# Modulation in plain fp32 on four column groups of TensorE, the first norm prepared beside it, and the scan's decay rows brought by DMA

## The edit

The modulation keeps its weights in plain fp32. A piece is 128 rows by 2048 columns; its four quarters of 512 columns are multiplied by the same two columns of conditions into partitions 0, 32, 64 and 96 and four banks of PSUM, on four groups of 32 columns of TensorE. There is no split. Stream, gains, shifts, squares and roots of the first norm are moved into this stage. In the scan the cumulated rows go to DRAM and come back spread over 128 partitions, one DMA for each of 32 units into eight buffers; GpSimd adds the mask; ScalarE takes the exponential in place. The mask copies in bf16 and the preparation of the rows by VectorE are gone. In the grouped attention the products with the values write all 128 partitions, head after head, and the results are taken singly and later in the loop. Not shown: removed lines of the modulation (above), the guard `if not prepared` around the norm's other preparations, and the constant `sel`, which is no longer an input.

```diff
--- before.py
+++ after.py
@@ -166,78 +166,129 @@
         def _(dve):
             dve.memset(pad, 0.0).then_inc(zeroed, 1)
-            dve.tensor_copy(k.identb.bitcast(BF16), k.ident)
-            negb = k.negb.bitcast(BF16).rearrange("p (g t l) -> p g t l", g=2, t=NT)
-            for g, col in enumerate((C_NEGF, C_NEGB)):
-                for t in range(NT):
-                    dve.tensor_copy(negb[:, g, t, :], k.const[:, col:col + P])
...
+def norm_views(k, scratch, mod):
...
+def modulation_stage(k):
     nc, io = k.nc, k.io
...
+    CH, J, I = 512, 4, 2 * MOD // 2048
+    slots = [k.rw[:, 8 * D + a * 2048:8 * D + (a + 1) * 2048] for a in range(6)]
+    slots += [k.xt_r[:, a * 2048:(a + 1) * 2048] for a in range(3)]
+    R = len(slots)
+    cond_in, cond_T, silu_ok = k.sem("cond_in"), k.sem("cond_T"), k.sem("cond_silu")
+    w_in = [k.sem(f"mod_w_in{a}") for a in range(R)]
+    used, taken, bias_in = k.sem("mod_w_used"), k.sem("mod_rows_taken"), k.sem("mod_bias_in")
+    stored = [k.sem(f"mod_rows_out{i}") for i in range(I)]
+    stream_in, gains_in, gain_ready = k.sem("stream_in"), k.sem("gains_in"), k.sem("gain_ready")
+    squared, root = k.sem("squared"), k.sem("root")
+    gains, shifts, g, _, junk, stat = norm_views(k, k.rw[:, 0:8 * D], True)
+    c_rows = k.misc[0:16, 64:64 + P]
+    c_cols = k.misc[:, 64 + P:64 + P + 16]
+    rows = [k.r23[32 * j:32 * j + 2, 0:I * CH] for j in range(J)]
+    pieces = [(i, kk) for i in range(I) for kk in range(KD)]
     with k.stage() as block:
         @block.sync
         def _(sp):
+            def load(c):
+                i, kk = pieces[c]
+                layer, col = divmod(i * 2048, MOD)
+                sp.dma_start(slots[c % R], io["w_mod"][layer][kk * P:(kk + 1) * P, col:col + 2048])\
+                    .then_inc(w_in[c % R], 16)
+            def store(i):
+                sp.wait_ge(taken, J * (i + 1))
+                for j in range(J):
+                    at = (i * J + j) * CH
+                    sp.dma_start(k.mods[:, at:at + CH], rows[j][:, i * CH:(i + 1) * CH]).then_inc(stored[i], 16)
             sp.dma_start(c_rows[0:8, :], io["c"].rearrange("a (k p) -> (a k) p", p=P)).then_inc(cond_in, 16)
             sp.dma_start(c_rows[8:16, :], io["c_ctx"].rearrange("(k p) -> k p", p=P)).then_inc(cond_in, 16)
...
+            for c in range(4):
+                load(c)
+            bias = io["b_mod"].rearrange("a l -> (a l)").rearrange("(i j n) -> j i n", j=J, n=CH)
+            for j in range(J):
+                for cond in range(2):
+                    sp.dma_start(rows[j][cond:cond + 1, :].rearrange("a (i n) -> a i n", n=CH), bias[j:j + 1])\
+                        .then_inc(bias_in, 16)
+            for c in range(4, len(pieces)):
+                if c >= R:
+                    sp.wait_ge(used, J * (c - R + 1))
+                load(c)
+                if c == KD + R:
+                    store(0)
+                    sp.dma_start(k.h[:, 0:LT, :], io["x"][0].rearrange("(t p) d -> p t d", p=P)).then_inc(stream_in, 16)
+                    sp.dma_start(k.h[:, LT:NT, :], io["ctx"][0].rearrange("(t p) d -> p t d", p=P)).then_inc(stream_in, 16)
+                if c == 2 * KD + R:
+                    store(1)
+                    sp.wait_ge(stored[0], 16 * J)
+                    sp.dma_start(g, io["norm1_g"][0:1, :].to_broadcast([P, D])).then_inc(gains_in, 16)
+                    for cond in range(2):
+                        sp.dma_start(gains[:, cond, :], k.mod_row(cond, 0, 1)).then_inc(gains_in, 16)
+                        sp.dma_start(shifts[:, cond, :], k.mod_row(cond, 0, 0)).then_inc(gains_in, 16)
+                if c == 3 * KD + R:
+                    store(2)
+            for i in range(3, I):
+                store(i)
+            for i in range(1, I):
+                sp.wait_ge(stored[i], 16 * J)
         @block.tensor
         def _(pe):
             pe.wait_ge(cond_in, 32)
             pe.transpose(k.ps[:, 7, 0:16], c_rows, k.ident[0:16, 0:16]).then_inc(cond_T, 1)
+            pe.wait_ge(silu_ok, 1)
+            for c, (i, kk) in enumerate(pieces):
+                pe.wait_ge(w_in[c % R], 16 * (c // R + 1))
+                if i >= 2 and kk == 0:
+                    pe.wait_ge(taken, J * (i - 1))
+                for j in range(J):
+                    pe.matmul(k.ps[32 * j:32 * j + 2, i % 2 * J + j, :], c_cols[:, kk:16:8],
+                              slots[c % R][:, j * CH:(j + 1) * CH], start=(kk == 0), stop=(kk == KD - 1)).then_inc(used, 1)
         @block.scalar
         def _(act):
             act.wait_ge(cond_T, 1)
             act.activation(c_cols, k.ps[:, 7, 0:16], ACT.Silu).then_inc(silu_ok, 1)
...
+            act.wait_ge(stream_in, 32)
+            link = Chain(act, squared)
+            for t in range(NT):
+                link(act.activation(junk, k.h[:, t, :], ACT.Square, accum_out=stat[:, 0, t:t + 1]))
+            act.activation(stat[:, 1, :], stat[:, 0, :], ACT.Sqrt, bias=k.eps, scale=1.0 / D).then_inc(root, 1)
         @block.vector
         def _(dve):
...
+            dve.wait_ge(bias_in, 16 * 2 * J)
+            for i in range(I):
+                dve.wait_ge(used, J * KD * (i + 1))
+                for j in range(J):
+                    part = rows[j][:, i * CH:(i + 1) * CH]
+                    dve.tensor_tensor(part, k.ps[32 * j:32 * j + 2, i % 2 * J + j, :], part, ALU.add).then_inc(taken, 1)
+                if i == I - 2:
+                    dve.wait_ge(root, 1)
+                    dve.reciprocal(stat[:, 2, :], stat[:, 1, :])
+                    dve.wait_ge(gains_in, 16 * 5)
+                    for cond in range(2):
+                        dve.scalar_tensor_tensor(out=gains[:, cond, :], in0=gains[:, cond, :], scalar=1.0, in1=g,
+                                                 op0=ALU.add, op1=ALU.mult).then_inc(gain_ready, 1)
 
 
@@ -285,10 +331,11 @@
 
         @block.scalar
         def _(act):
-            link = Chain(act, squared)
-            for i, t in enumerate(tiles):
-                link(act.activation(junk, src(t), ACT.Square, accum_out=stat[:, 0, i:i + 1]))
-            act.activation(stat[:, 1, 0:T], stat[:, 0, 0:T], ACT.Sqrt, bias=k.eps, scale=1.0 / D).then_inc(root, 1)
+            if not prepared:
+                link = Chain(act, squared)
+                for i, t in enumerate(tiles):
+                    link(act.activation(junk, src(t), ACT.Square, accum_out=stat[:, 0, i:i + 1]))
+                act.activation(stat[:, 1, 0:T], stat[:, 0, 0:T], ACT.Sqrt, bias=k.eps, scale=1.0 / D).then_inc(root, 1)
             if turning:
                 for i, t in enumerate(tiles):
...
@@ -580,10 +628,12 @@
     v["conv"] = part(2 * CONV_W).rearrange("p (s n) -> p s n", s=2)
     v["btok"] = part(NT * 256).rearrange("p (t n) -> p t n", t=NT)
     sel_at = at
-    v["sel"] = part(16 * P)[0:SEL_ROWS, :]
+    spare_at = at
+    part(16 * P)
     cb_at = at
-    v["cb"] = part(2 * TOK).rearrange("p (g n) -> p g n", g=2)
-    v["decay"] = part(4 * TOK).rearrange("p (s d n) -> p s d n", s=2, d=2)
+    v["cb"] = k.rw[:, 0:2 * TOK].rearrange("p (g n) -> p g n", g=2)
+    part(2 * TOK)
+    later = part(4 * TOK)
     v["xd"] = part(4 * NT * HD).rearrange("p (s d t n) -> p s d t n", s=2, d=2, t=NT)
     sc = rest[:, cb_at:cb_at + 6 * D]
     v["diag"] = sc[:, 0:6 * 5 * P].rearrange("p (c w n) -> p c w n", c=6, w=5)
@@ -609,9 +659,10 @@
     v["rowf"] = small(TOK)[0:16, :]
     v["rowb"] = small(TOK)[0:16, :]
 
-    stacked = k.overlay("cum_parts", k.misc_at + at2, 2 * TOK, F32R)[0:SEL_ROWS, :]
-    v["row_parts"] = [stacked[:, d * TOK:(d + 1) * TOK] for d in range(2)]
-    v["sel_r"] = k.overlay("sel_r", rest_at + sel_at, 16 * P, F32R)[0:SEL_ROWS, :]
+    v["decay"] = [rest[:, spare_at + s * TOK:spare_at + (s + 1) * TOK] for s in range(2)]
+    v["decay"] += [m[:, at2 + s * TOK:at2 + (s + 1) * TOK] for s in range(2)]
+    v["decay"] += [later[:, s * TOK:(s + 1) * TOK] for s in range(4)]
+    v["cum_in"] = [k.nc.alloc_semaphore(f"cum_in{s}") for s in range(len(v["decay"]))]
     return v
 
 
@@ -626,6 +677,14 @@
     return Product(k, "xbc", groups, v["ring"], lambda which, eng, j, ps, link: copy_out(which, eng, dsts[j], ps))
+def load_cum(k, v, sp, u):
+    s = u % len(v["decay"])
+    row = u % 2 * HEADS + u // 2
+    sp.dma_start(v["decay"][s], k.cums[row:row + 1, :].to_broadcast([P, TOK])).then_inc(v["cum_in"][s], 16)
 def conv_stage(k, v):
@@ -666,7 +725,12 @@
             sp.dma_start(dtb_b, io["ssm_dt_bias"].rearrange("a d h -> a (d h)").to_broadcast([P, 32]))\
                 .then_inc(bc_in, 16)
             sp.dma_start(v["bc"][:, 64:80], io["ssm_D"].to_broadcast([P, 16])).then_inc(bc_in, 16)
-            sp.dma_start(v["sel"], io["sel"]).then_inc(sel_in, 16)
+            sp.wait_ge(cum_rows, 1)
+            for d, row in enumerate((v["rowf"], v["rowb"])):
+                sp.dma_start(k.cums[d * HEADS:(d + 1) * HEADS, :], row).then_inc(cum_out, 16)
+            sp.wait_ge(cum_out, 32)
```

(148 more changed lines are left out.)

16 lines of the change are left out of this document (5 added, 11 removed).

## What the kernel has to compute

```python
m  = (silu(c) @ w_mod[i] + b_mod[i]).reshape(b, 6, D)       # w_mod (2, 1024, 6144)
mc = (silu(c_ctx) @ w_mod[i] + b_mod[i]).reshape(6, D)
xn = rmsnorm(h, norm1_g[i]) * (1 + m[:, 1]) + m[:, 0]       # ctx: mc in place of m
...
# scan, 16 heads, 2 directions, chunks of 128 tokens
a_cum  = cumsum(dt * a)
decay  = exp(where(tri, a_cum[..., :, None] - a_cum[..., None, :], -inf))
cb     = einsum('bclgn,bcsgn->bgcls', cc, bc)
y_diag = einsum('bgjcls,bcsgjp->bclgjp', cb[:, :, None] * decay, xd)
...
# grouped-query attention, 16 heads of 64, 512 queries, 768 keys
o = softmax(q @ k.T * 64**-0.5) @ v
```

## Baseline

| | |
|---|---|
| Time, median of 3 | 3274.51 us (3273.43 to 3278.32) |
| Profiled execution | 3278.15 us, span 3276.4 us, mean granted clock 0.869 |
| Busy | PE 81%, PEld 61%, DVE 58%, ACT 47%, POOL 21% |
| Modulation | first weight load issued at 7.5 us; first VectorE split at 24.24 us; row of results stored from 164.5 us; in 9 to 165 us PE busy 137.1 us, DVE 123.0 us, DMA share 0.95, 344 GB/s |
| First norm | begins at 169.8 us |
| Expert stages | 364 to 373 GB/s |
| Scan's rows in the convolution stage (L730 to L734) | 375.82 to 381.3 us on DVE |
| Diagonal stage | 413 to 563 us: PE busy 143.1, DVE 56.8, ACT 53.0, POOL 0.4 us, granted clock 0.51 |
| States stage: POOL, two inputs of 128x1024 (L974) | mean 1958 ns |
| Grouped attention | 2290 to 2480 us: PE busy 153.8, DVE 114.6, ACT 95.7 us, granted clock 0.99 |

### Its profile

One profiled execution on the slowest core, in us unless ns is written; L12 is line 12 of the kernel. 1 busy time (PEld: TensorE's weight loads), 2 busy tenths in 40 slices (PEclk: granted clock), 3 DMA queues, 4 the chain that ended last, 5 costly groups with the idle time before them and its releaser, 6 DMA issues. The chain is left out here.

```text
span 3276.4 us, 31857 instructions
## 1 busy us (share of the span) xinstructions
PE 2650.7 (81%) x12326; PEld 2002.7 (61%) x12334; DVE 1886.8 (58%) x2116; ACT 1542.7 (47%) x1729; POOL 673.1 (21%) x300
## 2 busy tenths in 40 slices
PE   6959899668997778539999998194887379999993
PEld 2349566356885446438888887172335368888882
DVE  6841643723223873438777775627663378777773
ACT  5631232121112652128777775323552067777772
POOL 0000000110001110025454553000000044545441
PEclk9979855889999889559999999595999589999996
DMA  8930000102323111429999995411001379999992
GB/s 300 363 104 9 6 1 1 52 19 71 103 59 71 17 11 58 165 83 383 373 368 371 371 373 205 150 51 39 1 1 41 130 276 371 364 370 366 364 359 97
DMA packets 170679, 566.53 MB, mean 173 GB/s; under 512 B 52739, under 2 KB 67691, under 8 KB 121323
## 3 DMA queue, kind: packets, MB, share of 16 engines
q1 hardware_dynamic: 151455, 543.43, 45.6%
q0 software_dynamic: 19072, 21.05, 1.9%
HBM read 567.01 MB, written 43.53 MB: 186 GB/s over the span
## 5 line engine op out<-in xcount | busy, mean ns | idle before, releaser
L1875 ACT ACTIVATE expert_parts<-expert_raw 128x2048 fp32r<-128x2048 f32 x384 | 732.6, 1921 | 234.2 <-PE ps L1714 149.5
L1774 DVE TENSOR_TENSOR expert_parts<-expert_raw,expert_parts 128x2048 fp32r<-128x2048 f32 x320 | 731.5, 2320 | 97.6 <-ACT expert_parts L1875 97.6
L1714 PE MATMUL ps<-expert_parts,expert_rows_T 128*128 128x512 f32 x3072 | 747.3, 399 | 4.7 <-DVE expert_rows_T L1932 4.7
L1714 PEld LDWEIGHTS ps<-expert_parts,expert_rows_T 128*128 128x128 f32 x3072 | 575.2, 189 | 140.7 <-DVE expert_rows_T L1932 5.5
L1714 PE MATMUL ps<-expert_parts,expert_hidden_T 128*128 128x512 f32 x1536 | 364.8, 393 | 7.5 <-issue 7.5
L1714 PEld LDWEIGHTS ps<-expert_parts,expert_hidden_T 128*128 128x128 f32 x1536 | 291.3, 190 | 70.6 <-issue 7.9
L1774 POOL TENSOR_TENSOR expert_parts<-expert_raw,expert_parts 128x2048 fp32r<-128x2048 f32 x64 | 302.4, 4725 | 22.3 <-ACT expert_parts L1875 20.6
L363 PE MATMUL ps<-const,work 128*128 128x128 f32 x224 | 53.1, 417 | 197.7 <-DVE work L345 101.6
L1736 POOL DMA_INDIRECT pairs<-expert_rows,misc x64 | 98.1, 1533 | 548.6 <-ACT expert_rows L1895 539.7
L1730 POOL DMA_INDIRECT expert_rows<-rows,misc x64 | 179.3, 2801 | 44.6 <-PE ps L1818 33.4
L363 PEld LDWEIGHTS ps<-const,work 128*128 128x128 f32 x224 | 42.8, 219 | 208.2 <-DVE work L345 106.4
(11 more groups left out here) (328 smaller groups left out, 4379.9 us busy)
## 6 DMA issues: line engine op xcount, KB each, us to landing
expert_raw<-in_moe_w_gate_dram SPq DMA_DIRECT2D x128, 1024.0 KB, 6.8
expert_raw<-in_moe_w_up_dram SPq DMA_DIRECT2D x128, 1024.0 KB, 7.5
expert_raw<-in_moe_w_down_dram SPq DMA_DIRECT2D x128, 1024.0 KB, 8.0
mod_raw<-in_w_mod_dram SPq DMA_DIRECT2D x48, 1024.0 KB, 5.7
naqkv_raw<-in_ab_w_in_dram SPq DMA_DIRECT2D x24, 512.0 KB, 3.6
work<-pairs SPq DMA_DIRECT2D x20, 512.0 KB, 8.9
work<-mods SPq DMA_DIRECT2D x16, 512.0 KB, 7.1
xbc_raw<-in_ab_w_in_dram SPq DMA_DIRECT2D x12, 512.0 KB, 4.7
```

The lines of the kernel that those rows point to most:

```text
L1714: mm = pe.matmul(out, stat[a], move[b], start=(first and i == 0), stop=(last and i == 2))
L1774: return eng.tensor_tensor(r["low"][i % SPLIT], r["raw"][i % RAW], r["high"][i % SPLIT].bitcast(F32), ALU.subtract)
L1875: act.activation(r["high"][i % SPLIT], r["raw"][i % RAW], ACT.Copy).then_inc(hi_ok, 1)
```

## Forecast, written ahead of the run

It took DMA to bound the modulation and TensorE the diagonal stage; terms of -16 modulation, -5 scan rows, -60 diagonal stage and +10 grouped attention sum to -71 us, with 3202 us forecast, range 3170 to 3230.

## Timing with the edit

The edit saved 2.4% of the run time.

| | before | after |
|---|---|---|
| Time, median | 3275.82 us of 4 runs (3273.43 to 3278.32) | 3198.32 us of 4 runs (3195.05 to 3201.91) |
| Ratio, 95% interval | | 0.9764, 0.9747 to 0.9781 |
| Profiled execution, span | 3276.4 us | 3198.9 us, span 3197.0 us |
| Mean granted clock | 0.869 | 0.859 |

The account below looks back on a forecast made before the run.

Parts of the forecast that it names:

- Modulation: forecast -16: Modulation without the split: first norm's tiles begin near 167 us instead of 182.9, 16 us less.
- the rate: Modulation: DMA moves some 56 MB at the 370 GB/s that the expert stages reach, taking 151 us.
- the split on VectorE: Modulation before: each 1 MB piece passes ScalarE, then VectorE, which needs 2.29 us and a hand-over of 0.51 us.
- The feared case, serial products: Modulation: column groups not side by side at the lower clock, 6.8 us a piece, stage 327 us; given little chance.
- Its price of 3365 us: Whole kernel: the time forecast if the modulation's products run serially at the lower clock; slower end overall given 0.04.
- Scan's rows: forecast -5: Convolution stage: scan's rows no longer pass VectorE between its convolutions (375.8 to 381.3 us), 5 us less.
- Diagonal stage: forecast -60: Scan's diagonal stage: broadcasts go, some 84 us and a start of 6 instead of 150; 85 less if the clock rises.
- the bound (TensorE's 5.2 us a head): Diagonal stage: of a head's 9.4 us on TensorE at a granted clock of 0.5, decay products keep 5.2.
- VectorE, at 3.6 us a head, stays below it: Diagonal stage: VectorE's 2 x (0.96 + 0.55) + 0.61 us a head stays below TensorE's 5.2.
- GpSimd's own term: Diagonal stage: GpSimd's two masks a head, each 768/1024 of 1.96 us, stay below TensorE's 5.2 us.
- the prediction's 90: Diagonal stage: length forecast as some 84 us for 16 heads and a start of 6, instead of 150.
- Grouped attention: forecast +10: Grouped attention: 96 full-width products at about 0.9 us each, partly absorbed by TensorE's waits, maxima no longer held up: 10 us more.

## Looking back

### Why the total was right and its terms were not

**The outcome.** The kernel went from 3275.8 to 3198.3 us, ratio 0.9764. The main cause is that TensorE no longer broadcasts the decay rows in the scan's diagonal stage, where it set the pace: with the scan's part alone put back the kernel took 3240.2 us, 41.9 more. The second is the modulation, after which the first norm starts 30.7 us earlier; nearly all of this lies at the two ends of the stage, 15.7 us before the first product and 13.5 behind the last. In the grouped attention the later takings (VectorE's copies of the results out of PSUM) give 6.5 us more. The forecast of 3202 us was 3.7 us off because its misses cancelled, and that is luck: 14.7 us too little in the modulation and 16.5 in the attention, 17.4 too much in the diagonal stage and 6.4 in the convolution stage. Its own terms, -71 us from 3274.5, give 3203.5 and not 3202.

**Modulation: forecast -16, measured -30.7.** The step that failed is the rate. The prediction took 370 GB/s for the freed stage, from expert stages that nothing had shown to be bound by DMA. Freed, a piece of 1 MB in rows of 8 KB came every 2.49 us, 421 GB/s. Fetched as four transfers with rows of 2 KB, as long as those of before, it came every 2.71 us, and the norm's first tile stood at 165.6 us instead of 152.2: a gain of 17 us, close to the 16 of the forecast. The first pieces of the kernel before, one transfer each in rows of 2 KB, also came 2.71 and 2.73 us apart, so it is the row's length and not the number of transfers. The Trainium skill's page "DMA: Bandwidth & Descriptors", section "Where 436 GB/s comes from", puts the ceiling of the ports at 435 GB/s and has the side of the memory bind at about 358; its section "Measured (HBM→SBUF, 128 partitions, SWDGE, issued from GpSimd)" has about 358 for each core when both cores of a pair stream. The 419 to 421 GB/s of this single core stay below the first figure and well above the second, which did not bind here.

The gain in parts, from the two timelines: the first product starts 15.7 us earlier (26.6 to 10.9), since it no longer waits for the long single-partition bias rows (VectorE had waited 14.7 us for them) and the load stage is shorter; the products last 135.7 us instead of 137.1, though pieces come every 2.49 us, since transfers of stream and gain rows pause them (8.24 us of waiting before 66.1 us and 7.82 before 92.4, where 0.6 to 1.5 is usual); and from the last product to the norm's first tile it is 5.7 us instead of 19.2, since the norm's squares, roots and gains are now made during the products. These three are read from the timelines; none of them was tried alone.

What held the stage before was misread too. The prediction named the split on VectorE; TensorE was busy for 137.1 of 138 us with twelve products a piece, 2.86 us, and VectorE for 120.7. Taking these products away gained little in that stretch (1.4 us), because DMA then set the pace. What the column groups do is keep plain fp32 from costing more: with all four products on one group a piece took 3.47 us at full clock, the products still began at 10.7 us but lasted 30.6 us longer, the norm started at 182.2 us, as before the change, and the kernel took 3229.9 us. The feared case, serial products, did not come; side by side the four take 1.04 or 1.89 us, both under 2.49. Its price of 3365 us was added up wrongly too: 327 us in place of 151 makes 3378 of the 3202. The Trainium skill's "TensorEngine Tiling (Array Packing)", section "Overview", has up to 4x for operands of at most 32; the trace shows 3.47 against 1.04 us, 3.3x.

**Scan's rows: forecast -5, measured +1.4.** The 5.4 us of VectorE did go, but the prediction took a busy engine for the one that ends the stage. TensorE's convolutions ran without a gap, 19.6 us for 60 records before and after, and ScalarE waited 4.85 us for the last of them in both. VectorE merely finished earlier and then waited 10.1 us instead of 4.1. The 1.4 us are not the work of the change: with the scan's part put back, VectorE's rows included, the stage took 65.2 us like the changed kernel's, and with only the masks of the next stage left out 63.4, like the 63.7 of before. What differs is the turning (transposes) behind the convolutions: 2.8 us for 16 records from 371.8 us on, at a granted clock of 0.68, and 2.2 us in the kernel before and in the run of 63.4, at 1.00. So the rows were worth nothing here; why the clock falls there in some runs stays open.

**Diagonal stage: forecast -60, measured -42.6.** Right were the bound (TensorE's 5.2 us a head) and the half clock, granted 0.52 in the stage. The step that failed is that VectorE, at 3.6 us a head, stays below it: its time was read from a stage in which GpSimd rested. While GpSimd adds a mask, a VectorE operation with two inputs from SBUF can stretch from 0.95 to 2.56 us or from 0.55 to 2.17. GpSimd's own term was too small too: a mask took it 1.8 to 2.5 us, where the prediction had 1.47. With the masks left out the stage took 87.3 us, the prediction's 90, instead of 106.1; with the same masks added by VectorE itself it took 98.5 us and the kernel 3190.8. So 18.8 us are the price of the masks on GpSimd, and 7.6 of them the part that is saved when VectorE adds them itself. The Trainium skill's "SBUF — State Buffer", section "SBUF: two separate sides", says why: VectorE with two SBUF inputs and GpSimd take turns at one shared pair of ports, and the loser waits for a whole instruction. The trace agrees: 2.56 - 0.95 = 1.6 us is about a mask's own time (1.8 us at the least), and VectorE's takings, which read one input from PSUM, stay at 0.60 to 0.62 us beside the same masks. The sign was there in the kernel before, in the states stage:

```profile
574.83 2.48 POOL L974 TENSOR_TENSOR work<-results,misc 128x1024 f32<-128x1024 f32 x1 [1.53 <-PE ps L963]
```

```profile
575.59 2.81 DVE L991 TENSOR_TENSOR work<-work,misc 128x1024 f32<-128x1024 f32 x1
...
582.08 1.23 DVE L991 TENSOR_TENSOR work<-work,misc 128x1024 f32<-128x1024 f32 x1
```

The same operation of VectorE takes 2.81 us beside GpSimd and 1.23 alone.

**Grouped attention: forecast +10, measured -6.5.** That full width loses the overlap of two halves was right: two products take 1.88 us instead of 1.08. But all of it fills a wait: the loop runs from the maxima over the exponential to the normalised rows, 2.8 us, TensorE's wait at its end fell from 1.05 to 0.34 us, and a turn of the loop without takings took 6.06 us, 6.20 before. The prediction let only a part be absorbed and gave the takings too little. With full-width products and the takings ahead of the maxima again the stage took 219.3 us, like the 219.2 of before; taking later made it 212.7. Each pair of takings had held back the next maxima: 7.21 us for that turn of the loop against 6.06.

What stays open: how the modulation's gain divides over its causes was read from the timelines and not tried; what the granted clock follows, there and behind the convolutions, is not known.

### What to carry to other kernels

An engine's time for an operation holds only beside the neighbours it was read with: before work is moved to GpSimd, count the VectorE operations with two SBUF inputs that will run beside it, and look for one in the trace that is longer than its kind. Before a stage is called bound by an engine, set the busy time of every engine against the same stretch; the one at 99% sets the pace there. Look at the ends of a stage as well: here 29 of 30.7 us lay before the first product and behind the last. Longer products or added work in a loop that waits for a chain of other engines are free up to the length of that wait, and a total that comes out right does not confirm its terms.

### What the runs showed of the hardware

- Four fp32 products of 512 columns on four groups of 32 columns take 1.04 to 1.89 us, on one group 3.47 us.
- One core streams 1 MB pieces in rows of 8 KB at 421 GB/s, and at 387 GB/s as four transfers with rows of 2 KB, with the DMA share at 1.0 in both. In one transfer with rows of 2 KB the kernel before had them 2.71 and 2.73 us apart, at 387 and 384 GB/s.
- Waiting for data between its pieces, TensorE was granted a lower clock (0.72 from 66 to 84 us), where the kernel before and the run with all products on one group, busy throughout, had 1.00. The run with rows of 2 KB had 1.00 as well, though TensorE was busy for only 7.98 of 18 us and its products lasted 1.89 us. Slower products cost nothing between the pieces, as 1.89 us is still below 2.49.
- An operation of VectorE on two SBUF inputs that met a mask of GpSimd took 2.56 us instead of 0.95; with no work on GpSimd all 32 of its kind took 0.95 us.
